# Modulation sums of the head on TensorE in 64-column halves, and the first projections in two halves of rows

### What does this kernel compute?

```python
def ada_modulate(x, c, norm_g, ada_w, ada_b):
    ada = jax.nn.silu(c) @ ada_w + ada_b
    shift, scale, gate = jnp.split(ada, 3, axis=-1)
    h = rmsnorm(x, norm_g) * (1.0 + scale[:, None, :]) + shift[:, None, :]
    return h, gate[:, None, :]

def even_layer(x, c, norm_g, ada_w, ada_b, in_w, ...):
    h, gate_res = ada_modulate(x, c, norm_g, ada_w, ada_b)
    a, u, v, gate = _split(h @ in_w, EVEN_SIZES)      # in_w: 1024 x 5120
    ya = pool_mixer(a, ...)
    yb = spatial_gating(u, v, ...)
    y = jnp.concatenate([ya, yb], axis=-1) * jax.nn.silu(gate)
    return x + gate_res * (y @ out_w)
```

### What was edited?

- All eight modulation units of the head are multiplied by TensorE. Each 128 x 128 block of weights goes in as two halves of 64 columns, against one column of `silu(c)`, and the sums stay in a few columns of one bank each. VectorE no longer takes part in them.
- The weights of `ev` 0 and `ev` 1 come as one unit with the upper 512 rows of both and two half-size units with the lower 512 rows. The upper halves run as steps of their own, one after modulation unit 4 and one after unit 7; the lower halves follow as the jobs.
- The 22 row loads are issued ahead of the copies of `x`. Two of the four copies and two of the four squares go to VectorE, and the scaling by the norm goes in two parts. The turn of the parameters (`params`) moves to after unit 2.
- Before `x` lands eight fill-in matmuls run instead of five, and the four after its transposes are gone.
- Two later modulation units, which stood behind `ev` 1 and `ev` 2, drop back in the order, and two more stand behind the gates `egb`.

```diff
 UNIT = 2048
 CB = 256
 RAW = 3
-EARLY = {3: 8, 4: 16, 5: 24, 9: 116, 11: 124, 15: 116, 17: 124, 19: 116, 21: 124}
-REUSED = {9: 3, 11: 4, 15: 9, 17: 11, 19: 15, 21: 17}
+EARLY = {3: 8, 4: 16, 5: 24, 9: 116, 10: 120, 11: 124, 14: 116, 16: 124, 18: 116, 20: 124}
+REUSED = {9: 3, 10: 5, 11: 4, 14: 9, 16: 11, 18: 14, 20: 16}
 SPL = 3
 PLE_LO, PLE_W = (3, 5), (24, 32)
 BUSY = {"norm1": (8, 2), "mix": (2, 2), "ffn": (1, 2), "gate": (1, 2)}
-WIDE = 128
-ADA_BEHIND = {"ev": (1, 2, 3), "ea": (0, 1, 2, 3), "ega": (1, 3)}
+ADA_BEHIND = {"ev": (3,), "ea": (0, 1, 2, 3), "egb": (0, 2), "ega": (1, 3)}
 NBANK = 4
 EPS = 1e-6
 WINDOWS = (2, 4, 8, 16)
 PAD = max(WINDOWS)
-ADA_PE = (0, 2, 4, 6)
+ADA_PE = tuple(range(8))
 ADA_K, ADA_N = 4, 512
 ADA_DVE = [n for n in range(24) if n not in ADA_PE]
 GLA_H, GLA_C, GLA_TAU = 4, 64, 16.0
...
     def even(name, kind, w, c0, layout_="F"):
 
         for i in range(4):
-            job(name, kind, i, layout_, [ev0_unit if (name, i) == ("ev", 0) else unit(w, 0, KD, c0 + i * CB, CB)], KD, 0, HR(0))
+            if (name, i) in (("ev", 0), ("ev", 1)):
+                job(name, kind, i, layout_, [ev_upper, ev_lower[i]], KD // 2, 0, HR(0))
+            else:
+                job(name, kind, i, layout_, [unit(w, 0, KD, c0 + i * CB, CB)], KD, 0, HR(0))
             if i in ADA_BEHIND[name]:
                 ada(*later_ada.pop(0))
 
...
     ada(0, 0, 0, 1)
     step("first_sum")
     ada(0, 1, 0, 0)
+    step("params")
     ada(0, 1, 0, 1)
-    ev0_unit = unit(even_w, 0, KD, 2048, CB)
+    ev_upper = unit(even_w, 0, KD // 2, 2048, 2 * CB)
     step("first_scale")
     step("first_split")
-    step("params")
     step("ada_half", 0)
     ada(0, 0, 1, 0)
+    step("modulate", 0)
+    step("ev_upper", 0)
     ada(0, 0, 1, 1)
-    step("modulate", 0)
     ada(0, 1, 1, 0)
     ada(0, 1, 1, 1)
+    step("ev_upper", 1)
+    ev_lower = [unit(even_w, KD // 2, KD // 2, 2048 + i * CB, CB) for i in range(2)]
+    step("ada_half", 1)
     step("second_split")
-    step("ada_half", 1)
     step("modulate", 1)
     even("ev", "copy_t", even_w, 2048, "T")
     step("sgu_w")
...
     for i in range(4):
         step("sgu_z", i)
         job("egb", "gate", i, "F", [unit(even_w, 0, KD, 4096 + i * CB, CB)], KD, 0, HR(0))
+        if i in ADA_BEHIND["egb"]:
+            ada(*later_ada.pop(0))
     pool_u = unit(ins["pool_w"][0].rearrange("g c d -> (g c) d"), 0, 8, 0, CB)
     for g in range(4):
         job("pool", "pool", g, "F", [pool_u], 2, 8 + 2 * g, lambda xc: ("p_lo", 1), k0=2 * g)
...
             visits += 1
         j["projected"] = visits
 
+    for n, u in enumerate((ev_upper, *ev_lower)):
+        units[u]["visited"] = 2 + n
+    for i in range(2):
+        jobs["ev", i]["projected"] = 3 + i
+
     ctx = ExitStack()
     with ctx:
         def sb(name, shape, dt=F32):
...
                     unit_loaded(sp, REUSED[u])
                     if units[REUSED[u]]["ada"] is None:
                         split_done(sp, units[REUSED[u]])
+                    if EARLY[u] == EARLY[ev_lower[0]] and REUSED[u] == ev_lower[0]:
+                        split_done(sp, units[ev_lower[1]])
                 if u not in EARLY and ring(u) >= RAW:
                     old = units[at_ring[ring(u) - RAW]]
                     if old["ada"] is None:
...
                         act.wait_ge(S("merged"), 4)
                     nc.scalar.activation(w_of(units[u])[0][:, 0:n], raw_of(u)[:, 0:n], ACT.Copy).then_inc(S("split_hi"), 1)
 
-            def squares(n, src, sq, wait, behind=None):
-                for q in range(4):
-                    wait(act, q)
-                    nc.scalar.activation(ar(sq + 2 * q, 2), src[:, 2 * q:2 * q + 2, :], ACT.Square).then_inc(S("squares"), 1)
-
-                if behind:
-                    behind()
-                plain_root(n)
-
             def plain_root(n):
                 act.wait_ge(S("sum_sq"), n + 1)
                 link(nc.scalar.activation(rstd[:, :], M[0][:, 0:T], ACT.Ln, bias=eps_col, scale=1.0 / D))
...
             def load_x():
                 act.wait_ge(S("c_turned"), 1)
                 nc.scalar.activation(silu_c[:, :], PJ[0][:, 0:KD], ACT.Silu).then_inc(S("silu_c"), 1)
-                for q in range(4):
+                load_all_rows()
+                for q in (0, 2):
                     act.wait_ge(S("x_turned"), q + 1)
                     nc.scalar.activation(x[:, 2 * q:2 * q + 2, :], M[q][:, :].rearrange("p (c t) -> p c t", c=2), ACT.Copy).then_inc(S("x_ready"), 1)
 
...
                 nc.scalar.activation(cols[:, :, :], PJ[1][:, 0:2 * P].rearrange("p (c t) -> p c t", c=2), ACT.Copy).then_inc(S("params"), 1)
 
             def first_sum():
+                act.wait_ge(S("x_ready"), 4)
+                for q in range(2):
+                    nc.scalar.activation(ar(E_["sq"] + 2 * q, 2), x[:, 2 * q:2 * q + 2, :], ACT.Square).then_inc(S("squares"), 1)
                 act.preload_act_table_set(LOG_EXP)
-                squares(0, x, E_["sq"], lambda e, q: e.wait_ge(S("x_ready"), q + 1), load_all_rows)
+                plain_root(0)
 
             def first_split():
                 split_to(1)
...
                 unit_loaded(dve, u)
                 if a == 0:
                     dve.wait_ge(S("silu_c"), 1)
-                if 5 <= n < 8:
-                    dve.wait_ge(S("ada_used"), n - 3)
-                elif n in (8, 10):
-                    dve.wait_ge(S("ada_used"), n - 2)
-                elif 12 <= n < 20 and n % 2 == 0:
+                if 12 <= n < 20 and n % 2 == 0:
                     dve.wait_ge(S("ada_used"), n // 2 + 3)
                 elif n % 2:
                     dve.wait_ge(S("ada_acc"), a)
                 w, acc = raw_of(u).rearrange("p (k n) -> p k n", k=ADA_K), acc_of(n)
                 for k in range(ADA_K):
                     at = ADA_K * (n % 2) + k
-                    if k == 0 and (n < 8 or n % 2 == 0):
+                    if k == 0 and n % 2 == 0:
                         i_ = V.tensor_scalar(acc, w[:, k, :], silu_c[:, at:at + 1], None, ALU.mult)
                     else:
                         i_ = V.scalar_tensor_tensor(out=acc, in0=w[:, k, :], scalar=silu_c[:, at:at + 1], in1=acc, op0=ALU.mult, op1=ALU.add)
...
                 return V.scalar_tensor_tensor(out=mod[:, layer, :], in0=ada_c[:, layer, 8:16], scalar=1.0,
                                               in1=vec("norm_g", 8 * layer, 8), op0=ALU.add, op1=ALU.mult)
 
+            def load_x():
+                for q in (1, 3):
+                    dve.wait_ge(S("x_turned"), q + 1)
+                    V.tensor_copy(x[:, 2 * q:2 * q + 2, :], M[q][:, :].rearrange("p (c t) -> p c t", c=2)).then_inc(S("x_ready"), 1)
+
             def first_split():
                 split_to(1)
 
+            def second_split():
+                split_to(2)
+
             def first_sum():
+                dve.wait_ge(S("x_ready"), 4)
+                for q in range(2, 4):
+                    V.tensor_tensor(ar(E_["sq"] + 2 * q, 2), x[:, 2 * q:2 * q + 2, :], x[:, 2 * q:2 * q + 2, :], ALU.mult).then_inc(S("squares"), 1)
                 dve.wait_ge(S("squares"), 4)
                 V.tensor_tensor(flat(E_["sq"], 4), flat(E_["sq"], 4), flat(E_["sq"] + 4, 4), ALU.add).then_inc(S("x_scaled"), 1)
 
...
                 dve.wait_ge(S("ada_used"), 4 * half + 4)
                 at = 4 * half
                 for part in range(2):
-                    sums = pair_sums(2 * half + part)[:, 0:4 * WIDE].rearrange("p (c w) -> p c w", c=4)[:, :, 0]
+                    sums = pair_sums(2 * half + part)[:, 0:4]
                     i_ = V.tensor_tensor(ada_c[:, 0, 8 * part + at:8 * part + at + 4], sums, vec("ada_b", 8 * part + at, 4), ALU.add)
                 link(i_)
                 V.scalar_tensor_tensor(out=mod[:, 0, at:at + 4], in0=ada_c[:, 0, 8 + at:12 + at], scalar=1.0,
...
                     for k in range(4):
                         lower(0, k)
                     return
-                dve.wait_ge(S("x_scaled"), 2)
+                dve.wait_ge(S("x_scaled"), 3)
                 dve.wait_ge(S("modulation"), 2)
                 dve.wait_ge(S("normed"), 4)
                 for k in range(4, 9):
...
 
             def first_scale():
                 dve.wait_ge(S("rstd"), 1)
-                V.tensor_tensor(normed_at(0), x[:, :, :], bc(rstd[:, :], KD), ALU.mult).then_inc(S("x_scaled"), 1)
+                for k in (0, 4):
+                    V.tensor_tensor(normed_at(0)[:, k:k + 4, :], x[:, k:k + 4, :], bc(rstd[:, :], 4), ALU.mult).then_inc(S("x_scaled"), 1)
 
             def norm_part(q):
                 sq = O_["sq"]
...
                 pe.wait_ge(S("const_in"), 16)
                 pe.wait_ge(S("c_in"), 16)
                 turn(PJ[0][:, 0:KD], c_rows).then_inc(S("c_turned"), 1)
-                for _ in range(5):
+                for _ in range(8):
                     nc.tensor.matmul(M[1][:, 0:T], K("ones"), cst[:, 0:T], start=True, stop=True)
```

(40 more changed lines are left out.)

### What did one profiled run look like?

The page is one execution under the profiler, slowest core; times in us unless marked ns, Lnnn a source line. Parts: engine busy times, 40 slices in busy tenths (PEclk is TensorE's granted clock), DMA queues, the critical chain, the costliest instruction groups (busy, mean ns, idle before and its releaser), DMA issues.

```text
span 958.3 us, 19474 instructions
## 1 busy us (share of the span) xinstructions
PE 935.9 (98%) x8621; PEld 907.2 (95%) x8621; DVE 643.6 (67%) x741; ACT 522.8 (55%) x614; POOL 2.1 (0%) x14
## 2 busy tenths in 40 slices
PE   7899999999999999999999999999999999999998
PEld 7899999999999999899899999999889999999998
DVE  2897887865677456566689876555676665466565
ACT  3445454445554467963476663467656654454445
POOL 0000000000000000000000000000000000000000
PEclk9999999999999999999999999999999999999999
DMA  9999557874566443367445443243326467556521
GB/s 340 362 366 325 174 176 237 287 227 149 160 221 222 144 153 115 115 204 241 133 139 172 133 134 111 68 132 133 99 72 215 133 206 230 180 176 197 178 89 44
DMA packets 153439, 172.30 MB, mean 180 GB/s; under 512 B 4000, under 2 KB 137692, under 8 KB 153228
## 3 DMA queue, kind: packets, MB, share of 16 engines
q1 hardware_dynamic: 151696, 167.43, 54.3%
q10 hardware_dynamic: 1660, 3.63, 1.1%
HBM read 170.00 MB, written 1.05 MB: 178 GB/s over the span
## 4 chain that ended last, share of the span: by engine, by line
PE 49%; DVE 5%; ACT 3%; issue 1%; POOL 0%; POOLq 0%; DVEq 0%
PE pj L2593 39%; PE pj L2552 1%; PE m_all L2043 1%; PE pj L2553 1%; ACT w_hi L930 1%; PE pj L2554 1%; PE m_all L2316 1%; PE m_all L2299 1%; PE m_all L2443 1%; PE pj L2409 1%; DVE w_lo L1432 0%; DVE work L1860 0%; PE m_all L2302 0%; PE m_all L2470 0%; DVE small L1861 0%
## 5 line engine op out<-in xcount | busy, mean ns | idle before, releaser
L1432 DVE TENSOR_TENSOR w_lo<-raw,w_hi 128x2048 fp32r<-128x2048 f32 (+1 forms) x126 | 285.5, 2269 | 134.7 <-ACT w_hi L930 134.1
L2593 PE MATMUL pj<-h_hi,w_hi 128*128 128x256 f32 x1224 | 347.2, 284 | 2.9 <-DVE h_lo L1869 1.1
L2593 PE MATMUL pj<-h_lo,w_hi 128*128 128x256 f32 x1224 | 341.6, 279 | 0.0
L2593 PE MATMUL pj<-h_hi,w_lo 128*128 128x256 f32 x1224 | 341.5, 279 | 0.0
L930 ACT ACTIVATE w_hi<-raw 128x2048 fp32r<-128x2048 f32 (+1 forms) x126 | 237.9, 1890 | 54.2 <-PE pj L2593 28.6
L2593 PEld LDWEIGHTS pj<-h_hi,w_hi 128*128 128x128 f32 x1224 | 228.9, 187 | 8.1 <-issue 5.8
L2593 PEld LDWEIGHTS pj<-h_lo,w_hi 128*128 128x128 f32 x1224 | 229.0, 187 | 0.3
L2593 PEld LDWEIGHTS pj<-h_hi,w_lo 128*128 128x128 f32 x1224 | 228.9, 187 | 0.2
L2593 PE MATMUL pj<-y_hi,w_hi 128*128 128x256 f32 x592 | 166.0, 280 | 1.1 <-issue 0.9
L2593 PE MATMUL pj<-y_hi,w_lo 128*128 128x256 f32 x592 | 165.4, 279 | 0.0
L2593 PE MATMUL pj<-y_lo,w_hi 128*128 128x256 f32 x592 | 165.1, 279 | 0.0
(11 more groups left out here) (399 smaller groups left out, 1122.5 us busy)
## 6 DMA issues: line engine op xcount, KB each, us to landing
raw<-in_odd_in_w_dram SPq DMA_DIRECT2D x28, 1024.0 KB, 5.3
raw<-in_w_in_dram SPq DMA_DIRECT2D x23, 1024.0 KB, 5.4
raw<-in_ada_w_dram SPq DMA_DIRECT2D x22, 1024.0 KB, 7.3
raw<-in_w_ff_in_dram SPq DMA_DIRECT2D x16, 1024.0 KB, 5.4
raw<-in_w_ff_out_dram SPq DMA_DIRECT2D x16, 1024.0 KB, 5.5
raw<-in_even_in_w_dram SPq DMA_DIRECT2D x13, 1024.0 KB, 5.8
raw<-in_even_out_w_dram SPq DMA_DIRECT2D x8, 1024.0 KB, 5.9
raw<-in_odd_out_w_dram SPq DMA_DIRECT2D x8, 1024.0 KB, 5.4
```

The costliest lines, as they stand in the source:

```text
L1432: V.tensor_tensor(lo[:, 0:n], raw_of(u)[:, 0:n], hi[:, 0:n].bitcast(F32), ALU.subtract).then_inc(done, 1)
L2593: m = nc.tensor.matmul(to, a_, b_, start=(s == 0 and q == 0 and (fb == 0 or not together)), stop=(s == len(steps_) - 1 and q == 2), skip_g ...
```

### What were the times without the change?

| what | before |
|---|---|
| time, median of 3 runs | 960.37 us (960.01 to 960.43) |
| profiled execution, its own time | 960.04 us |
| its span in the profile | 958.3 us |
| TensorE busy (matmul) in the span | 935.9 us, 98% |
| VectorE busy, ScalarE busy | 643.6 us, 522.8 us |
| mean granted TensorE clock | 0.998 of full speed |
| first projection matmul (L2593) | at 37.22 us |
| TensorE busy in 0 to 10 us of the span | 5.12 us |
| TensorE busy in 50 to 140 us | 90.0 us of 90 |
| VectorE busy in 60 to 70, 70 to 80, 80 to 90 us | 9.29, 9.65, 4.58 us |
| DMA in the stretches from 10 to 90 us | 337 to 387 GB/s |

### What did the forecast say?

TensorE was taken as the bound: 2.6 us saved at least, new waits of 2.5 to 4 us replacing 2.3 us, and 0 to 1 us lost at the gates, gave 958.1 us, range 954.5 to 962.5 us.

### What happened to the run time?

The kernel now needs 0.94% more time.

The changed kernel takes 968.78 us (median of 4 runs, 967.24 to 972.15), the kernel before 960.19 us (4 runs, 958.91 to 960.43). The ratio is 1.0094, with a 95% interval of 1.0068 to 1.0121: slower by about 9 us, outside the forecast range and on the other side.

A forecast was written before the change was run, and what follows sets the result against it.

The forecast's parts named there:

- Two modulation units behind the gates: Later, among the gates: two units of about 3 us of VectorE each, ahead of a 0.9 us pause; 0 to 1 us lost.
- The price of a unit in two halves of 64 columns: In the head: 64 entries per unit, at most 2.3 us on TensorE, so eight units take 18.4 us.
- the rows of a later stage: Profile rows of a later stage running 32 entries of such weights in 1.15 us, used to price the head's units.
- The new waits in the head: TensorE waits in the head for operands, splits and the second modulation: 2.5 to 4 us against 2.3 us replaced.
- the waits for the operands and for the lower halves: In the head: first upper half waits for its weight split and modulation, lower halves for two splits and the second modulation.
- The saving: On TensorE in the head: 0.7 us from faster units plus 1.9 us of dropped fill-in, 2.6 us at least.
- The way to the other side: In the head: one-column matmuls run at 3.73 us a unit, 10.7 us more work, time about 964 us.
- former pauses: TensorE's pauses for the modulation in the head before the change: 1.6 us between 25 and 30 us, 0.7 us next.

### Why was the prediction wrong?

The forecast was 958.1 us, a gain of about 2 us; the change cost 9 us. Two causes make most of that loss: a low clock of TensorE in the head, which comes from matmuls with a single moving column, and two later modulation units put behind the gates. Each was isolated. With `silu(c)` repeated over 64 columns and nothing else changed, the ratio to the kernel before falls from 1.0094 to 1.0041, a gain of 5 us; with the two units moved back and nothing else changed, to 1.0060, a gain of 3 us; with both, to 1.0034. So the two gains overlap by some 2.5 us, and 3 us of the 9 remain.

**Two modulation units behind the gates: the forecast allowed 0 to 1 us, and in the old kernel they cost about 4.5 us.** With this one part put into the old kernel, it took 963.41 us instead of 959.33 us, a ratio of 1.0047 (1.0034 to 1.0061). The forecast saw that about 3 us of VectorE's work would come ahead of a pause that was already there, and gave no reason why at most 1 us of it would reach TensorE. VectorE needs about 6.2 us for each gate job, with a single gap of 0.7 us in which it waits for ScalarE, so the delay is hardly caught up: in the changed kernel the split that TensorE needs ends at 134.89 us, 2.1 us after TensorE ran dry. And the pause costs more than its length, since the granted clock is 0.66 in the five microseconds after it, which by an estimate takes another 1.7 us (0.34 of 5 us). In the profiled execution with the two units moved back behind the jobs where they were before, the changed kernel lost only 0.7 us in this part instead of 5.2. By the times of several executions the same move gained less: 3 us in the changed kernel, and 0.3 us on top of the 64 columns (962.75 to 962.48 us).

**The clock in the head: the forecast had no term for it, and it costs 4 to 5 us.** The price of a unit in two halves of 64 columns was right at full clock: 3.90 us for the first two, 1.95 us each against "at most 2.3". But after these two units, each of them matmuls of one moving column, the granted clock fell from 1.00 to 0.66 while TensorE was busy 5.00 of 5 us, and it stayed between 0.50 and 0.76 until 45 us. The sum of squares took 3.55 us instead of 1.89, and the last three units 8.17 us (5.92 with 64 columns). The kernel before used 128 repeated columns here, and its clock was 1.00 in all of these stretches. With `silu(c)` repeated over 64 columns, units of the same length left the clock at 1.00 until 25 us, the step that follows the first four projections came 4.2 us earlier than in the changed kernel, and 5 us of the loss were gone. Putting the four fill-in matmuls back instead changed nothing: the clock still fell to 0.50, and the one run took 970.83 us. So the rows of a later stage were a sound source for the pace, but they were read without the 64 moving columns that stood in them.

Two places of the Trainium skill bear on this. "TensorEngine Tiling (Array Packing)", section "Instruction Overhead", says that a matmul with a free dimension of one takes as long as one with 60; the trace agrees as far as it goes, with 3.90 us for 128 entries of one column and 3.95 us for as many of 64. "TensorE: Matmul & The Clock Gate", Part 1, says of the clock that "the default state is throttled, and activity releases the throttle"; the trace agrees in that the clock fell under the one-column units and rose again in the projections, and it shows that a full busy share in the profile is no sign of a full clock.

**The new waits in the head: put at 2.5 to 4 us, measured at 4.7 us with 64 columns and at 6.6 us with 64 columns and the later units back in place.** (In the changed kernel itself they are only 1.1 us, as TensorE is late at the low clock.) The forecast named the waits for the operands and for the lower halves, and those came to 2.0 and 0.5 us in the former kernel, 0.8 and 0.5 us in the latter. It missed two. One stands ahead of modulation unit 4, 2.2 and 2.7 us long, and is for the weights of that unit: the last piece of their load lands at 24.13 and 24.16 us, and TensorE starts on them at 24.22 and 24.25. In the changed kernel these times are 24.32 and 24.41. So a TensorE that is faster ahead of this unit only waits longer there. In the kernel before, these weights were there at 23.42 us and TensorE came to them at 27.39. The other is 1.9 us ahead of the third projection (`ev` 2), where the split stands on VectorE behind a modulation unit. Units behind the gates avoid this wait.

**The saving was right at full clock, and did not come in the changed kernel:** the forecast had 2.6 us or more from faster units and fewer fill-ins. At the better clock of the 64 columns the eight units took 16.4 us, against 19.1 us before; in the changed kernel they took 20.4 us. The norm's root did come 4 us earlier. In the kernel with 64 columns and the later units moved back, the second projection was done at 46.96 us, some 2 us earlier than before, and none of that was left at the transposes after the fourth projection (61.47 us against 61.54).

**The way to the other side that the forecast named, units at 3.73 us each, is not what happened.** The pace was there; the clock was not.

**The forecast also stood above its own sum.** Its saving of 2.6 us, less 0.2 to 1.7 us for the new waits beyond the old ones and 0 to 1 us at the gates, makes a gain of 1.2 us in the middle, not 2.3. And units at 3.73 us, 10.7 us more work less 1.9 us of fill-ins and 2.3 us of former pauses, would have given about 967 us, not 964.

What stays open: with both causes taken away the kernel is still slower by a ratio of 1.0034 (1.0022 to 1.0046). With fill-in matmuls that held the clock at 1.00 through the whole head the ratio was 1.0031, so what is left there is not the clock of the head. In the profiled executions of these two kernels the difference to the kernel before is only 0.4 and 1.3 us at a group of matmuls near 212 us, behind the gates; but these two executions were the shortest of their kernels, and what the longer ones lose, no trace shows. Without the fill-ins the longest of six executions (963.21 us) had the same mean granted clock as the shortest (960.69 us), 0.996, so their difference is hardly the clock. Why the two gains overlap is open too.

### What carries over to other kernels?

Price a TensorE step by a row that has its moving columns as well as its weights, and look at the granted clock after it: columns that cost no time (here 64 took 3.95 us where one took 3.90) can pay for themselves by keeping the clock up. Before moving work to a "later, quieter" stage, compare that engine's time per job there with the job's pace, not its mean share: VectorE was 83 to 97% busy from 115 to 140 us, and 2.8 us more on it came out as a pause plus a stretch of low clock. An engine that gets through the head faster gains only what the next split and the next transfer let through; here one transfer landed at 24.0 to 24.6 us in all six kernels with the changed head.

### What did the runs show of the hardware that was not expected?

- Alternating halves of 64 weight columns run at 0.030 us an entry (3.90 us for 128), against 0.117 us for 128 weight columns (3.73 us for 32, in the kernel before): twice the entries in about half the time. The forecast had this pace; that the number of moving columns, 1 or 64, made no difference to it was new.
- The granted clock fell while TensorE was busy without a gap: 0.66 from 15 to 20 us in the changed kernel, after 3.9 us of one-column matmuls, and 1.00 in the same stretch with 64 columns.
- A wait of 2.1 to 2.2 us on TensorE at the gates was followed by a stretch of 0.66 to 0.71 in all four kernels that had it (the changed kernel, the same with 64 columns, the same with the fill-ins back, and the kernel before with the units there), and so were the two waits of 2.2 and 2.0 us in the head with 64 columns (0.70). Pauses of 0.9 and of 1.5 to 1.6 us at the gates were not, and neither were the 1.9 us ahead of `ev` 2 in the head, after which the clock was 1.00. Fill-in matmuls in the waits of the head kept the clock at 1.00 from 20 to 30 us, where it was 0.87 and 0.79 without them.
